# Norms of a fp32 trunk: low parts made inside the last residual additions, squares summed by one ones-matrix product, one inverse norm kept in DRAM

**Profiler page.** One profiled execution on the slowest core, in us unless ns is written; L12 is line 12 of the kernel. 1 busy time (PEld: TensorE's weight loads), 2 busy tenths in 40 slices (PEclk: granted clock), 3 DMA queues, 4 the chain that ended last, 5 costly groups with the idle time before them and its releaser, 6 DMA issues.

```text
span 3057.0 us, 42569 instructions
## 1 busy us (share of the span) xinstructions
PE 2962.4 (97%) x16838; PEld 2908.7 (95%) x16838; DVE 1590.3 (52%) x2335; ACT 404.2 (13%) x688; POOL 1066.8 (35%) x452
## 2 busy tenths in 40 slices
PE   7899999989999999999899999999999999999998
PEld 6899989889999999999899989999899999999998
DVE  6465563775555555555633365520455555555555
ACT  4112020320000000000311221300300000000004
POOL 4232232233333333333133223343433333333331
PEclk9999999989999999999899999999899999999999
DMA  2131121201111111111011111111111111111111
GB/s 91 42 69 39 49 44 48 43 28 42 42 41 41 41 41 41 41 43 41 25 42 40 33 58 43 34 41 42 42 35 42 41 41 42 46 43 41 41 41 62
DMA packets 198782, 133.27 MB, mean 44 GB/s; under 512 B 6714, under 2 KB 188602, under 8 KB 198714
## 3 DMA queue, kind: packets, MB, share of 16 engines
q1 hardware_dynamic: 198714, 132.27, 15.3%
HBM read 121.75 MB, written 10.50 MB: 43 GB/s over the span
## 4 chain that ended last, share of the span: by engine, by line
PE 92%; DVE 6%; issue 1%; ACT 0%; POOL 0%; DVEq 0%; POOLq 0%; ACTq 0%
PE ps L588 85%; DVE xn_lo L1296 2%; PE ps L1029 1%; DVE sq_f L1267 1%; PE ps L610 1%; PE ps L782 1%; PE ps L953 1%; PE ps L838 1%; PE ps L810 0%; PE ps L844 0%; PE ps L840 0%; PE ps L818 0%; DVE ssum_f L1268 0%; PE ps L733 0%; PE ps L621 0%
## 5 line engine op out<-in xcount | busy, mean ns | idle before, releaser
L588 PE MATMUL ps<-xn_hi,w_hi 128*128 128x384 f32 x3480 | 1194.4, 343 | 35.3 <-DVE xn_lo L1296 19.7
L544 POOL TENSOR_TENSOR w_hi<-w_raw,ones 128x1024 fp32r<-128x1024 f32 x213 | 532.2, 2498 | 1912.7 <-PE ps L588 1896.1
L588 PE MATMUL ps<-xn_hi,w_lo 128*128 128x384 f32 x3480 | 1182.3, 340 | 0.5 <-issue 0.5
L588 PE MATMUL ps<-xn_lo,w_hi 128*128 128x384 f32 x3480 | 1182.5, 340 | 0.0
L588 PEld LDWEIGHTS ps<-xn_hi,w_hi 128*128 128x128 f32 x3480 | 661.3, 190 | 43.3 <-DVE xn_lo L1296 17.5
L588 PEld LDWEIGHTS ps<-xn_lo,w_hi 128*128 128x128 f32 x3480 | 661.4, 190 | 0.5
L588 PEld LDWEIGHTS ps<-xn_hi,w_lo 128*128 128x128 f32 x3480 | 660.7, 190 | 0.0
L548 POOL TENSOR_TENSOR w_lo<-w_raw,w_hi 128x1024 fp32r<-128x1024 f32 x213 | 529.9, 2488 | 16.7
L1611 DVE TENSOR_TENSOR xT<-xT,ps 128x384 f32<-128x384 f32 x528 | 279.3, 550 | 172.3 <-PE ps L588 172.3
L588 PE MATMUL ps<-hg_hi,w_hi 128*128 128x384 f32 x1056 | 358.0, 339 | 0.0
L588 PE MATMUL ps<-hg_hi,w_lo 128*128 128x384 f32 x1056 | 356.0, 337 | 0.0
(11 more groups left out here) (265 smaller groups left out, 2361.5 us busy)
## 6 DMA issues: line engine op xcount, KB each, us to landing
w_raw<-in_f_w_gu_dram SPq DMA_DIRECT2D x88, 512.0 KB, 3.8
w_raw<-in_f_w_down_dram SPq DMA_DIRECT2D x44, 512.0 KB, 3.5
w_raw<-in_b_w_in_dram SPq DMA_DIRECT2D x32, 512.0 KB, 4.1
w_raw<-in_a_w_in_dram SPq DMA_DIRECT2D x24, 512.0 KB, 4.1
w_raw<-in_b_w_out_dram SPq DMA_DIRECT2D x16, 512.0 KB, 4.2
out_dram<-y_out SPq DMA_DIRECT2D x9, 512.0 KB
x_in<-in_x_prompt_dram SPq DMA_DIRECT2D x8, 512.0 KB, 5.5
c_nat<-in_state_C_dram SPq DMA_DIRECT2D x8, 512.0 KB, 5.9
```

Of the source, the lines that this page charges most:

```text
L544: nc.gpsimd.tensor_tensor(w_hi[s][:, :, :], w_raw[r][:, :, :], ones[:, :].unsqueeze(1).to_broadcast([P, KD, P]), ALU.mult)\
L588: ins = pe.matmul(out, w[slot][:, k, :], x(k), start=(first and n == 0), stop=(last_one and n == total - 1))
```

**Starting point.**

- median of 3 runs: 3065.05 us (3055.99 to 3076.29)
- span of the profiled execution: 3057.0 us
- TensorE matmul busy: 2962.4 us (97%), 16,838 instructions
- VectorE busy: 1590.3 us (52%)
- ScalarE busy: 404.2 us (13%)
- GpSimd busy: 1066.8 us (35%)
- mean granted TensorE clock: 0.982 of full speed
- chain that ended last: 92% TensorE, 6% VectorE

**Computes.**

```python
def rmsnorm(x, g):
    y = xf * lax.rsqrt(jnp.mean(xf * xf, axis=-1, keepdims=True) + EPS)
    return (y * g.astype(jnp.float32)).astype(x.dtype)
...
for i in range(DEPTH):                       # DEPTH = 2
    xn = rmsnorm(x, g_mix[i])
    y = mlstm_mixer(xn, ...) if i == 0 else chunk_mlp_mixer(xn, ...)
    x = x + y
    x = x + swiglu(rmsnorm(x, g_ffn[i]), f_w_gu[i], f_w_down[i])
y = rmsnorm(x, g_final)
```

**Patch.**

- Norms 1, 2: VectorE's last pass over the heads (the last FFN iteration) is taken out of its loop, and each residual addition n is followed by the low part of the tile that addition n-1 ended.
- Norm 3: the last two projection steps are taken out of the loop, and the low parts of a token group follow the last addition of that group; ScalarE makes the high parts of blocks 0 to 6 earlier, in another order, gated by a new semaphore `bo_half`.
- Norms 0 to 3: VectorE adds the squares down to one tile of 128x384 instead of two; one product of a ones matrix with that tile gives the sums on all partitions; ScalarE takes the square root of 128x384 and VectorE its reciprocal, in place. Row sums, diagonals, the widening product and its copy go. Norm 4 keeps row sums, of one tile instead of two.
- The chunk MLP's inverse norm goes to DRAM once it is made and is loaded back, broadcast to all partitions, after the token mixing product; `widen(3)` goes.

```diff
+            def sum_all(n, g, b=7):
+                pe.wait_ge(summed, NG * n + g + 1)
+                if g == 2:
+                    pe.wait_ge(r_root, NG * n + 1)
+                pe.matmul(bank(b - g % 2), ones[:, :], tok((ssum_f if n else ssum_a)[:, :], g), start=True, stop=True)\
+                    .then_inc(r_sum, 1)
...
-            def widen(k, src, b=7):
-                for g in range(NG):
-                    pe.wait_ge(r_diag, NG * k + g + 1)
...
                             if first and c == 0 and g == 0:
-                                row_sums(n)
+                                sum_all(n, 0)
+                                sum_all(n, 1)
                             if first and c == 0 and g == 1:
-                                widen(k, lambda g: sq_f[:, 0, g, :])
+                                sum_all(n, 2)
...
-            widen(3, lambda g: t_b[:, g % 2, :])
...
+                for g in range(NG):
+                    act.wait_ge(r_sum, NG * n + g + 1)
+                    act.activation(tok(dst[:, :], g), bank(b - g % 2), ACT.Sqrt, bias=eps_t[:, :], scale=1.0 / D)\
+                        .then_inc(r_root, 1)
...
-                dve.tensor_tensor(tok(ss[:, :, :], g), sq[:, 0:2, :], sq[:, 2:4, :], ALU.add).then_inc(summed, 1)
+                link(dve.tensor_tensor(sq[:, 0:2, :], sq[:, 0:2, :], sq[:, 2:4, :], ALU.add))
+                dve.tensor_tensor(tok(ss[:, :], g), sq[:, 0, :], sq[:, 1, :], ALU.add).then_inc(summed, 1)
...
+            def lower(n, gain, g, k):
+                dve.wait_ge(n_hi, hi_done(n, g, k))
+                dve.scalar_tensor_tensor(tok(xn_lo[:, k, :], g), tok(xT[:, k, :], g), gains[:, gain + k:gain + k + 1],
+                                         tok(xn_hi[:, k, :], g).bitcast(F32), ALU.mult, ALU.subtract).then_inc(n_lo, 1)
+
+            def invert(n, dst):
+                for g in range(NG):
+                    add_up(n, g)
+                for g in range(NG):
+                    dve.wait_ge(r_root, NG * n + g + 1)
+                    dve.reciprocal(tok(dst[:, :], g), tok(dst[:, :], g)).then_inc(r_ready, 1)
+                dve.wait_ge(r_ready, NG * (n + 1))
...
                         .then_inc(wd_add, 1)
+                    if last_head and n > 0:
+                        lower(1, G_FFN, *BY_GROUP[n - 1])
...
-            norm(2, G_MIX + KD, 2, rstd_b)
+                        if before_mixer and m > 0:
+                            lower(2, G_MIX + KD, *BY_GROUP[m - 1])
...
+            for n in range(6):
+                project(KD // 2 - 1, n)
+                if n >= 3:
+                    dve.wait_ge(bo_add, 6 + NG * LAST_K + n - 3 + 1)
+                    for k in range(KD):
+                        lower(3, G_FFN + KD, n - 3, k)
...
+            sp.wait_ge(r_ready, NG * 3)
+            sp.dma_start(rstd_kept, rstd_b[0:1, :]).then_inc(b_rstd_kept, 16)
...
+            sp.wait_ge(mx_mm, 4 * NT)
+            sp.dma_start(rstd_b[:, :], rstd_kept.to_broadcast([P, TOK])).then_inc(b_rstd_back, 16)
```

More of the change, by code:

```diff
@@ L89, with hi_order, hi_done, lo_done @@
 P_ORDER = [(g, f) for a in range(2) for g in range(NG) for f in range(KD * a, KD * (a + 1))]
+BY_GROUP = [(g, k) for g in range(NG) for k in range(KD)]
+LAST_K = KD - 1
+HI_AFTER_BO = ([(g, k) for g in (0, 1) for k in range(LAST_K)] + [(0, LAST_K)]
+               + [(2, k) for k in range(LAST_K)] + [(1, LAST_K), (2, LAST_K)])
+def hi_order(n):
+    return HI_AFTER_BO if n == 3 else BY_GROUP
+def hi_done(n, g, k):
+    return KD * NG * n + hi_order(n).index((g, k)) + 1
+def lo_done(n, g, k):
+    return KD * NG * n + BY_GROUP.index((g, k)) + 1
 LN_DVE = [NP, 0, 2, 4, 6]
@@ L159, in build @@
             hold_q = sb("hold_q", [P, TOK], F32, part)
-            ssum_a = sb("ssum_a", [P, 2, TOK], F32, part)
+            ssum_a = sb("ssum_a", [P, TOK], F32, part)
             sq_a = sb("sq_a", [P, NG, KD, TG], F32, part)
@@ L214, in build @@
         gtok = num_flat[:, 8 * H * NT:8 * H * NT + NT * 2 * H].rearrange("p (c g) -> p c g", c=NT)
-        r_tok0 = nstat[:, 0, :]
         gT = qT
@@ L226, in build @@
             rstd_f = sb("rstd_f", [P, TOK], F32, part)
-            ssum_f = sb("ssum_f", [P, 2, TOK], F32, part)
+            ssum_f = sb("ssum_f", [P, TOK], F32, part)
             sq_f = sb("sq_f", [P, NG, KD, TG], F32, part)
@@ L252, in build @@
         row_buf = [w_s_in[:, :, :].rearrange("p g s -> p (g s)"), t_b[:, :, :].rearrange("p a t -> p (a t)")[:, 0:RQ]]
+        rstd_kept = nc.dram_tensor("rstd_kept", [1, TOK], F32, kind="Internal").ap()
         ps = [ctx.enter_context(nc.psum_tensor(f"ps{b}", [P, 512], F32)) for b in range(8)]
@@ L270, in build @@
         squared, summed = sem("squared"), sem("summed")
-        r_sum, r_root, r_done = sem("r_sum"), sem("r_root"), sem("r_done")
-        r_diag, r_wide, r_ready = sem("r_diag"), sem("r_wide"), sem("r_ready")
+        r_sum, r_root, r_ready = sem("r_sum"), sem("r_root"), sem("r_ready")
+        y_sum, y_root, y_done = sem("y_sum"), sem("y_root"), sem("y_done")
+        b_rstd_kept, b_rstd_back = sem("b_rstd_kept"), sem("b_rstd_back")
         n_full, n_hi, n_lo = sem("n_full"), sem("n_hi"), sem("n_lo")
@@ L313, in build @@
         ps_hi, ps_lo = sem("ps_hi"), sem("ps_lo")
-        bo_mm, bo_add = sem("bo_mm"), sem("bo_add")
+        bo_half, bo_mm, bo_add = sem("bo_half"), sem("bo_mm"), sem("bo_add")
         yt_pe, yt_act, yt_dve = sem("yt_pe"), sem("yt_act"), sem("yt_dve")
@@ L597, in ready @@
                 def ready(k):
-                    pe.wait_ge(n_lo, KD * (NG * norm + g) + k + 1)
+                    pe.wait_ge(n_lo, lo_done(norm, g, k))
                 return passes(bank(b), phase.slots[u], range(KD), lambda k: tok(xn_hi[:, k, :], g),
@@ L608, in row_sums @@
                     pe.wait_ge(summed, NG * n + c // TPG + 1)
[L609 to L612, removed]
-            def widen(k, src, b=7):
-                for g in range(NG):
-                    pe.wait_ge(r_diag, NG * k + g + 1)
-                    if g == 2:
-                        pe.wait_ge(r_ready, NG * k + 1)
-                    pe.matmul(bank(b - g % 2), ones[:, :], src(g), start=True, stop=True).then_inc(r_wide, 1)
+                    ins = pe.matmul(bank(b, NT)[:, c:c + 1], ssum_f[:, c * P:(c + 1) * P], ones[:, 0:1],
+                                    start=True, stop=True)
+                ins.then_inc(y_sum, 1)
             pe.wait_ge(const_ok, 1)
@@ L700, in between @@
                 if n == 0:
-                    row_sums(0, 4)
+                    sum_all(0, 0, 4)
                 elif n == 1:
-                    widen(0, lambda g: sq_a[:, 0, g, :], 4)
+                    sum_all(0, 1, 4)
+                    sum_all(0, 2, 4)
                 elif n == 2:
@@ L891, in _, with ffn @@
                 head(h)
-            def ffn(layer, phase, n, k):
+            def ffn(layer, phase, n):
                 gm, um, gs, hf, hl, dm, da = (x[layer] for x in (g_mm, u_mm, g_silu, h_full, h_los, d_mm, d_add))
@@ L941, in ffn @@
                     body(i)
-            ffn(0, W_FFN0, 1, 1)
+            ffn(0, W_FFN0, 1)
             def v_turn(i, m):
@@ L971, in _ @@
                 if n == 3:
-                    row_sums(2)
+                    sum_all(2, 0)
+                    sum_all(2, 1)
                 if n == 4:
-                    widen(2, lambda g: sq_f[:, 0, g, :])
-                    pe.wait_ge(r_ready, NG * 3)
+                    sum_all(2, 2)
                 for m in range(min(2 * (n - 5), n - 1), min(2 * (n - 4), n)):
                     if n >= 5:
+                        pe.wait_ge(r_root, NG * 3)
                         v_turn(0, m)
@@ L1056, in _ @@
                                      ready)
-                        if a == 1:
-                            ins.then_inc(bo_mm, 1)
-            ffn(1, W_FFN1, 3, 4)
+                        ins.then_inc(bo_mm if a else bo_half, 1)
+            ffn(1, W_FFN1, 3)
             pe.wait_ge(d_add[1], 6 + 24 * N_FFN)
@@ L1068, in _ @@
                         row_sums(4)
-                        pe.wait_ge(r_done, 5)
+                        pe.wait_ge(y_done, 1)
                     if t >= 8:
@@ L1081, in _, with norm @@
         def _(act):
-            def norm(n, gain, added, squares_free=None):
+            def norm(n, gain, added, dst, squares_free=None, b=7):
                 def squares(g):
@@ L1089, in squares @@
                         .then_inc(squared, 1)
[L1091 to L1097, removed]
+                for g, k in hi_order(n):
+                    added(g, k)
+                    out, says = (xn_hi, n_hi) if n < 4 else (x_gain, n_full)
+                    act.activation(tok(out[:, k, :], g), tok(xT[:, k, :], g), ACT.Copy,
+                                   scale=gains[:, gain + k:gain + k + 1]).then_inc(says, 1)
+                    if squares_free is None and k == KD - 1:
                         squares(g)
@@ L1102, in norm @@
                         squares(g)
```

(86 more changed lines are left out.)

**Effect.** Run time went down by 1.2%.

The changed kernel takes 3028.23 us (median of 4 runs, 3021.72 to 3036.42) against 3064.58 for the kernel before: a ratio of 0.9881, 95% interval 0.9850 to 0.9912. It is 36 us faster, 1.2%, and not the 60 us that were forecast.

What follows compares the result with a forecast made beforehand. TensorE was taken to bound the kernel (92% of the chain), VectorE only where a norm begins. Stretches 57, less 6 for reciprocals, plus 4 at widen(3) and 5 at norms 0 and 4, gave 60 us: 3005 us, range 2988 to 3024.

Steps and rivals of the forecast that it cites:

- a drip of operands: Where a norm begins: VectorE's 24 low parts take 20 us, TensorE idles 7 to 10 us, granted clock about 0.8.
- about 25 us stay of each stretch: Norms 1, 2 and 3: stretches of 47.0, 42.9 and 42.0 us shrink to about 25, saving 57 us together.
- six PSUM banks absorb that: Residual additions with low parts: each outlasts the matmuls behind it a little, absorbed by six banks; no cost charged.
- its 6 us for the reciprocals: Reciprocals over 384 columns: 2 to 3 us each, some 2 us per norm waiting ahead of the second gate block.
- the small terms: Outside the three stretches: 4 us gained at the widen(3) stretch and 5 us at norms 0 and 4.
- norms 0 and 4 together: Norms 0 and 4: lose half or more of their row sums, gain a VectorE addition; 5 us saved.
- the second use of the chunk MLP's inverse norm: The widen(3) stretch: TensorE idles 5.4 of 8.2 us; about 4 go, the gating chain stays.
- The counter-case: VectorE, slowed by GpSimd splits and wide reciprocals, delivers late; TensorE stands, clock falls; about 3045 us (within 1%: chance 0.09).
- The extra instruction fetches: Unrolled loop bodies: they cost fetches, part of the case for about 3045 us; no size of their own.

**Why the prediction was wrong.**

**What was right.** The forecast said that VectorE, and not TensorE, sets the pace where a norm begins, that placing each low part inside the residual additions removes a drip of operands and idle time with a lowered clock, and that the row sums go. All three show: TensorE's waits for low parts (19.7 us before) are gone, 168 of its instructions are gone, and the granted clock in the stretches rose from about 0.8 to 0.91. The direction was right: 36 us faster, 3028.2 against 3064.6.

**The step that failed.** It was "about 25 us stay of each stretch: 22, 18 and 17 us saved, 57 together". That took the stretch to be as long as TensorE's own work in it, and put at nothing that VectorE, with a low part behind each addition, falls behind TensorE ("six PSUM banks absorb that"). At norm 1 VectorE's last low part ended 7.5 us behind TensorE's last matmul of the heads, 3.2 of them because two low parts were stretched beside GpSimd's splits, and the banks did not absorb it, since their release stood behind that low part. Measured between the same two events, the stretches of norms 1, 2 and 3 went from 49.6, 47.9 and 46.0 us to 37.4, 36.7 and 36.3: 12, 11 and 10 us, 33 together. The forecast for them, less its 6 us for the reciprocals, was 51. So 18 of the 24 us that are missing from the 60 are here; the small terms below, forecast at 9 us, hold most of the rest.

**The main cause of the measured time.** The change takes 20 us of low parts out of the path at each norm and shortens the sums, but leaves two things that keep TensorE waiting. First, the signals that free the PSUM banks stand behind all low parts in VectorE's list, or, at norm 2, behind a late last addition: TensorE stood 7.6, 6.3 and 6.7 us, and the next 96 matmuls took about 19 us in place of 17, together some 26 us. That late start set the length of the stretches at norms 1 and 3 in the changed kernel: VectorE had its sums ready and stood more than 5 us for TensorE's ones products. Second, right behind it, VectorE's own list: GpSimd's weight splits start when TensorE moves on, and a low part beside a split takes 2.1 to 2.8 us in place of 0.61. Runs separate the two. With the banks of the two FFNs released one by one alone, the kernel took 3034 us: the early start brought the splits forward, at norm 1 four low parts were stretched in place of two, and over norms 1 and 3 TensorE then waited 9.6 us for sums. With the splits held back alone it took 3033 us, for TensorE still stood 5.1 and 6.4 us for its banks. With both it took 3011 us, ratio 0.9825 (0.9800 to 0.9851), and the stretches of norms 1 and 3 were 28.8 and 29.5 us. The forecast's 25 us plus the one unit (4.2 us) that these edges add is 29: its sum was that of a kernel in which both are mended. Norm 2 was not mended in that run. With each bank's addition awaited singly there too, the squares moved behind the high parts and no split held, its stretch fell from 36.7 to 31.0 us; no run puts all of this together.

**The two halves.** With the low parts put back behind the additions and the new sums kept, the kernel took 3047 us, ratio 0.9947 (0.9929 to 0.9965). So the single ones product and what goes with it give about 16 us, the low parts' place about 19.

**The reciprocals.** The forecast charged 6 us, 2 per norm, at an estimated 2 to 3 us each. Each took 2.55 us, and with all of them replaced by a constant the kernel took 3021 us, 7 us less, though with intervals that overlap. The size fits, as far as that goes; the place does not. At norms 1 to 3 TensorE waited only 0.5 to 1 us for what hangs on them; most of the rest is at norm 0, where the gates wait for the third: from the end of the last ones product to the finished inverse norm 5.6 us, and 1.0 with the constant.

**The small terms.** For norms 0 and 4 together 5 us were forecast. Behind norm 0 the changed kernel was 2.2 us ahead in the profile, but another profile of the same code up to there was 3 us later, so one profile does not price it. The final norm gained nothing (12.4 us from the last addition to the first transpose behind the sums, 11.9 before), because VectorE's extra addition per group, 0.56 us, and its whole list of sums stand where TensorE's row sums stood. For the second use of the chunk MLP's inverse norm 4 us were forecast and 1.0 came: the broadcast load from DRAM is released only when the mixing matmuls are done, and took 3.9 us from issue to landing.

**The counter-case.** It named VectorE, slowed by GpSimd, delivering sums and inverse norms late, with TensorE standing and the clock falling, and put that at 3045 us. It happened by half, and deserved a term in the sum and not only a sentence: the range ended at 3024, 4 us under the median. The extra instruction fetches that it feared did not come: the two instruction queues moved 0.99 MB before and 0.85 after.

**Why low parts stretch and additions do not.** A low part reads two tiles in SBUF, the addition beside it one in SBUF and one in PSUM; beside a split only the first was stretched (2.08 to 2.66 us against 0.54). The halving additions of the squares, both inputs in SBUF, stretch too (2.87 us in place of 1.75, 3.06 in place of 0.96), and the reciprocal, with one input, does not (2.5 us beside a split as without). The Trainium skill, page "SBUF — State Buffer", section "Who interferes with whom", says that a VectorE instruction with two SBUF inputs contends with a GpSimd instruction that reads SBUF, and one with at most one such input, outside the two-port modes, doesn't. By that rule the low parts had to stretch beside the splits and the additions not; the trace agrees.

**What to carry to other kernels.**

When work is moved to an earlier place in an engine's list, look at what else that engine signals behind it: here six "bank free" signals slid behind the last of 24 low parts, and TensorE stood about 7 us for them at two norms. Price a stretch by the slowest list through it, with the stretches that its instructions take beside another engine, and not by the work of the engine that is to be kept busy. And an engine that starts earlier also releases others earlier: two edits that each gave nothing gave 17 us together (3028 to 3011), so try such a pair as a pair. And compare medians, or stretches between the same two events: the end of one and the same stage differed by up to 6 us between profiled executions here.

**What the runs showed of the hardware.**

- A low part of 128x384 (0.61 us) beside a GpSimd split took 2.08 to 2.77 us; with the banks released one by one, each of four ended 0.4 us after the split instruction beside it (splits to 620.91, 623.60 and 626.28; low parts to 621.32, 624.01 and 626.69).
- The reciprocal of 128x384 takes 2.55 us, seven times the multiply and add in its place (0.36 us), while that of 128x9 takes 0.22.
- In the changed kernel, with 6.3 to 7.6 us without a matmul ahead, the 96 that followed took 19.0 us (18.2 to 19.9 behind gaps of 5.1 to 8.1 us in the other runs); where they followed at once and without a break they took 16.8 to 17.1. With both edits, without such a gap, the clock granted in the stretch was 1.00, and with a gap of 5.1 us it was 0.90.
- An FFN iteration, 432 matmuls by the program, took 75.1 or 76.4 us from start to start, in every kernel profiled and nothing between. In the changed kernel's last FFN five of ten were long, with the splits held back alone nine. The last two of the ten, one long and one short, both had TensorE busy throughout at a granted clock of 1.00; what makes one long stays open (the windows from one's start to the next's: us, busy time and number of instructions, granted clock, DMA share, GB/s):

```profile
2818.60:2895.00 76.40, 76.40 (x434) 1.00 0.14 41
2895.00:2970.10 75.10, 75.10 (x434) 1.00 0.09 28
```
